# Expert down products as three products of rounded parts instead of one full-precision product

**Profiler page.** The page is one execution under the profiler, slowest core; times in us unless marked ns, Lnnn a source line. Parts: engine busy times, 40 slices in busy tenths (PEclk is TensorE's granted clock), DMA queues, the critical chain, the costliest instruction groups (busy, mean ns, idle before and its releaser), DMA issues.

```text
span 2389.8 us, 32910 instructions
## 1 busy us (share of the span) xinstructions
PE 2214.7 (93%) x12072; PEld 1744.8 (73%) x12072; DVE 1463.3 (61%) x2711; ACT 1041.9 (44%) x1914; POOL 381.8 (16%) x346
## 2 busy tenths in 40 slices
PE   5999989999898998999899999988998989999997
PEld 3897777787677776777569878776966767777775
DVE  3737765735655945666656487666275578366664
ACT  3423333534455324566335333345344542346662
POOL 2002200000000331344200121000000024124440
PEclk8999999999998999999989999999899999999999
DMA  8232332232215554766732222320321266446652
GB/s 294 71 95 63 93 93 89 67 93 76 75 58 190 196 227 171 284 242 240 249 128 88 86 64 89 124 76 27 111 80 58 80 216 246 178 170 248 247 191 112
DMA packets 192317, 333.71 MB, mean 140 GB/s; under 512 B 30624, under 2 KB 149280, under 8 KB 175904
## 3 DMA queue, kind: packets, MB, share of 16 engines
q1 hardware_dynamic: 169376, 305.33, 37.5%
q0 software_dynamic: 19296, 19.98, 2.6%
q10 hardware_dynamic: 3488, 6.30, 0.7%
HBM read 352.48 MB, written 51.38 MB: 169 GB/s over the span
## 4 chain that ended last, share of the span: by engine, by line
PE 73%; DVE 13%; ACT 5%; issue 4%; DMA 3%; SPq 1%; POOL 0%; ACTq 0%; POOLq 0%; DVEq 0%
PE ps L826 68%; PE ps L824 5%; DVE spare L1971 2%; DVE ring_rounded L1989 2%; DVE ssq L2124 1%; DVE nmax L2181 1%; DMA SQKV<-gate_logits 1%; ACT WH_rounded L1510 1%; DMA ring<-in_w_in 1%; DMA Y<-in_ada_w 1%; DVE SC L2530 1%; DVE ps L2178 1%; ACT SC L1638 1%; DVE X L2601 0%; DVE DQK L2126 0%
## 5 line engine op out<-in xcount | busy, mean ns | idle before, releaser
L826 PE MATMUL ps<-X_rounded,WH_rounded 128*128 128x512 f32 x768 | 340.1, 443 | 16.9 <-ACT CM L1562 6.5
L1989 DVE TENSOR_TENSOR ring_rounded<-ring,WH_rounded 128x512 fp32r<-128x512 f32 (+2 forms) x190 | 232.4, 1231 | 183.2 <-ACT WH_rounded L1510 183.0
L826 PE MATMUL ps<-H_rounded,WH_rounded 128*128 128x512 f32 x768 | 305.1, 397 | 6.0 <-DVE SC L2530 6.0
L826 PE MATMUL ps<-X_rounded,ring_rounded 128*128 128x512 f32 x768 | 304.7, 397 | 0.0
L826 PE MATMUL ps<-WH_rounded,X_rounded 128*128 128x256 f32 (+1 forms) x960 | 279.1, 291 | 17.5 <-issue 16.5
L826 PE MATMUL ps<-ring_rounded,X_rounded 128*128 128x256 f32 (+1 forms) x960 | 276.4, 288 | 0.0
L826 PE MATMUL ps<-WH_rounded,H_rounded 128*128 128x256 f32 (+1 forms) x960 | 276.1, 288 | 0.0
L1510 ACT ACTIVATE WH_rounded<-ring 128x512 fp32r<-128x512 f32 (+2 forms) x190 | 195.4, 1038 | 156.7 <-PE ps L826 99.5
L2866 POOL TENSOR_TENSOR M<-M,SC 128x512 f32<-128x512 f32 x48 | 82.9, 1737 | 1053.1 <-DVE SC L2530 1053.1
L826 PEld LDWEIGHTS ps<-X_rounded,WH_rounded 128*128 128x128 f32 x768 | 147.1, 192 | 88.5 <-issue 41.0
L826 PEld LDWEIGHTS ps<-WH_rounded,X_rounded 128*128 128x128 f32 x960 | 189.6, 198 | 21.2 <-issue 19.6
(11 more groups left out here) (388 smaller groups left out, 4557.7 us busy)
## 6 DMA issues: line engine op xcount, KB each, us to landing
ring<-in_w_in SPq DMA_DIRECT2D x272, 256.0 KB, 4.0
ring<-in_ada_w SPq DMA_DIRECT2D x80, 256.0 KB, 4.7
Y<-in_moe_w_down SPq DMA_DIRECT2D x18, 1024.0 KB, 6.9
ring<-in_w_branch SPq DMA_DIRECT2D x64, 256.0 KB, 5.1
ring<-in_moe_w_down SPq DMA_DIRECT2D x14, 1024.0 KB, 6.3
TM<-in_ada_w SPq DMA_DIRECT2D x12, 1024.0 KB, 10.3
DQK<-in_ada_w SPq DMA_DIRECT2D x12, 1024.0 KB, 9.2
gate_logits<-CM SPq DMA_DIRECT2D x44, 256.0 KB, 2.8
```

Of the source, the lines that this page charges most:

```text
L826: ins = nc.tensor.matmul(o, lhsT, rhs, start=start, stop=stop)
L1989: ins = v.tensor_tensor(low[j][:, at:at + size], ring[:, j, at:at + size], high[i][:, at:at + size].bitcast(F32), ALU.subtract)
```

**Timings so far.**

- time, median of 3 runs: 2391.28 us (2387.17 to 2393.78)
- the profiled execution's own time: 2391.41 us
- its span: 2389.8 us
- PE busy (matmul): 2214.7 us, 93%
- PE weight load busy: 1744.8 us, 73%
- DVE (VectorE) busy: 1463.3 us, 61%
- ACT (ScalarE) busy: 1041.9 us, 44%
- POOL (GpSimd) busy: 381.8 us, 16%
- chain that ended last: PE 73%, DVE 13%, ACT 5%, issue 4%, DMA 3%

**Computes.**

```python
D_MODEL, SEQ, DEPTH, N_EXPERTS, TOP_K, D_FF_EXPERT = 1024, 512, 2, 16, 2, 256

def moe(h, router_w, router_bias, w_gate, w_up, w_down):
    ...
    _, e_idx = lax.top_k(jnp.where(in_grp, sel, -jnp.inf), TOP_K)
    ...
    hid = jax.nn.silu(jnp.einsum('bsd,edf->bsef', h, w_gate)) * jnp.einsum('bsd,edf->bsef', h, w_up)
    return jnp.einsum('bsef,bse,efd->bsd', hid, combine.astype(h.dtype), w_down)

for l in range(DEPTH):
    ...
    h2 = modulate(rmsnorm(x, norm_ffn[l]), sh2, sc2)
    x = x + gt2[:, None, :] * moe(h2, router_w, router_bias, moe_w_gate[l], moe_w_up[l], moe_w_down[l])
```

**Patch.** The down weights of a block are split too. ScalarE copies them, rounded, into one buffer (`down_hi`, in four parts of 512 columns); GpSimd writes the low parts of the first three in place over the weights (or into the rounded view of the same place), VectorE that of the fourth. The hidden values get a high part from ScalarE's copy out of PSUM, and a low part by one more VectorE subtraction. The down product is then three matmuls of type fp32r where one of type float32 was, and it waits for all of these parts. On GpSimd the three subtractions stand behind the scatter and the indirect weight fetches of the same step.

```diff
+        hidden_r = rounded("SC", 4 * S, 2 * FF)
+        hidden_hi, hidden_lo = heads(hidden_r[:, 0:FF], 2), heads(hidden_r[:, FF:2 * FF], 2)
+        down_hi = rounded("SQKV", D, SLOT)
+        down_lo = [Y_r[:, 2 * SLOT:3 * SLOT], Y_r[:, 3 * SLOT:4 * SLOT], low[2], low[3]]
...
                 def down(j):
-                    s = (3 * j + 2) % SLOTS
-                    w = heads(experts[s], 2)
-                    eng.wait_ge(hidden_copied, p.so_far(hidden_copied))
-                    if SEQ[j] < NE:
-                        eng.wait_ge(place_loaded[s], p.next(place_loaded[s], 16))
+                    w = heads(down_hi, 2), heads(down_lo[j % AHEAD], 2)
+                    eng.wait_ge(act_ready, p.next(act_ready, 2))
+                    eng.wait_ge(down_low, p.next(down_low, 3))
                     for f in range(2):
                         if j:
                             eng.wait_ge(y_ready[f], p.so_far(y_ready[f]))
                         for k in range(2):
-                            ins = mm(bank((6, 1)[f]), hidden_T[:, k], w[:, k, f * 512:(f + 1) * 512], k == 0, k == 1,
-                                     last=k == 1)
+                            ins = three(bank((6, 1)[f]), (hidden_hi[:, k], hidden_lo[:, k]),
+                                        [x[:, k, f * 512:(f + 1) * 512] for x in w], k == 0, k == 1)
...
@@ ScalarE @@
+                def down_split(j):
+                    at = (3 * j + 2) % SLOTS
+                    if SEQ[j] < NE:
+                        eng.wait_ge(place_loaded[at], p.next(place_loaded[at], 16))
+                    if j:
+                        eng.wait_ge(down_done[1], p.next(down_done[1]))
+                    else:
+                        eng.wait_ge(h_stored, p.next(h_stored, 16 * NT))
+                    for q in range(4):
+                        part = slice(q * 512, (q + 1) * 512)
+                        sem = down_high if q < 3 else act_high
+                        act(down_hi[:, part], experts[at][:, part], ACT.Copy).then_inc(sem, p.gives(sem))
...
                         eng.wait_ge(hidden_turned, p.next(hidden_turned))
-                        act(hidden_T, bank3(3, 2, P), ACT.Copy).then_inc(hidden_copied, p.gives(hidden_copied))
+                        act(hidden_hi, bank3(3, 2, P), ACT.Copy).then_inc(act_high, p.gives(act_high))
+                        down_split(j)
...
@@ VectorE, end of step j @@
+                    if j < BLOCKS:
+                        eng.wait_ge(act_high, p.next(act_high))
+                        v.tensor_tensor(hidden_lo, bank3(3, 2, P), hidden_hi.bitcast(F32), ALU.subtract).then_inc(
+                            act_ready, p.gives(act_ready))
+                        part = slice(3 * 512, SLOT)
+                        eng.wait_ge(act_high, p.next(act_high))
+                        v.tensor_tensor(down_lo[j % AHEAD][:, part], experts[(3 * j + 2) % SLOTS][:, part],
+                                        down_hi[:, part].bitcast(F32), ALU.subtract).then_inc(act_ready, p.gives(act_ready))
...
@@ GpSimd, end of step j, behind gather(j + 2), scatter(j - 1) and over_expert @@
+                    for q in range(3 if j < BLOCKS else 0):
+                        part = slice(q * 512, (q + 1) * 512)
+                        eng.wait_ge(down_high, p.next(down_high))
+                        eng.tensor_tensor(down_lo[j % AHEAD][:, part], experts[(3 * j + 2) % SLOTS][:, part],
+                                          down_hi[:, part].bitcast(F32), ALU.subtract).then_inc(down_low, p.gives(down_low))
```

More of the change, by code:

```diff
@@ L412, in build @@
          h_copied, h_stored,
-         routed, expert_used, silu_ready, hidden_turned, hidden_copied, first_scaled, mixed_used,
+         routed, expert_used, silu_ready, hidden_turned, down_high, down_low, first_scaled, mixed_used,
          scaled, summed, act_high, act_ready) = (signal(n) for n in (
@@ L421, in build @@
              "h_copied", "h_stored", "routed", "expert_used", "silu_ready", "hidden_turned",
-             "hidden_copied", "first_scaled", "mixed_used", "scaled", "summed", "act_high", "act_ready"))
+             "down_high", "down_low", "first_scaled", "mixed_used", "scaled", "summed", "act_high", "act_ready"))
         waited = signal("waited")
@@ L554, in build @@
         hidden = [sc[:, i * S + FF:(i + 1) * S] for i in range(2)]
-        hidden_T = heads(sc[:, 4 * S:4 * S + FF], 2)
+        hidden_r = rounded("SC", 4 * S, 2 * FF)
+        hidden_hi, hidden_lo = heads(hidden_r[:, 0:FF], 2), heads(hidden_r[:, FF:2 * FF], 2)
+        down_hi = rounded("SQKV", D, SLOT)
+        down_lo = [Y_r[:, 2 * SLOT:3 * SLOT], Y_r[:, 3 * SLOT:4 * SLOT], low[2], low[3]]
         y_rows = flat(CM[:, :, :])[:, 0:D], spare[:, 0:D]
@@ L1421, in hidden_turn @@
                     eng.wait_ge(hidden_ready[i], p.so_far(hidden_ready[i]))
-                    if j:
-                        eng.wait_ge(hidden_copied, p.so_far(hidden_copied))
                     for k in range(2):
@@ L1426, in hidden_turn @@
                     ins.then_inc(hidden_turned, p.gives(hidden_turned))
-                    p.mark(hidden_copied)
                 def down(j):
-                    s = (3 * j + 2) % SLOTS
-                    w = heads(experts[s], 2)
-                    eng.wait_ge(hidden_copied, p.so_far(hidden_copied))
-                    if SEQ[j] < NE:
-                        eng.wait_ge(place_loaded[s], p.next(place_loaded[s], 16))
+                    w = heads(down_hi, 2), heads(down_lo[j % AHEAD], 2)
+                    eng.wait_ge(act_ready, p.next(act_ready, 2))
+                    eng.wait_ge(down_low, p.next(down_low, 3))
                     for f in range(2):
@@ L1886, in pair_high @@
                             act_high, p.gives(act_high))
-                for i in (0, 1):
+                def down_split(j):
[10 more added lines that the diff above has]
+                        act(down_hi[:, part], experts[at][:, part], ACT.Copy).then_inc(sem, p.gives(sem))
+                for i in (0, 1, 2, 5):
                     p.mark(place_loaded[i], 16 * (l == 0))
@@ L1910, in _ @@
                         eng.wait_ge(hidden_turned, p.next(hidden_turned))
-                        act(hidden_T, bank3(3, 2, P), ACT.Copy).then_inc(hidden_copied, p.gives(hidden_copied))
+                        act(hidden_hi, bank3(3, 2, P), ACT.Copy).then_inc(act_high, p.gives(act_high))
+                        down_split(j)
+                p.mark(down_done[1])
                 for k in range(2):
```

**Estimate beforehand.** The prediction took a loop from one down product to the next, through GpSimd's scatter, fetches and subtractions, as the bound: 22 us for blocks and 47 us for fetches per layer, 139 us in two layers, 2391 + 139 = 2530 us, range 2475 to 2585.

**After the run.** Change in run time: +7.5%.

The changed kernel takes 2569.15 us (median of 4 runs, 2565.52 to 2577.62) against 2389.23 us for the kernel before: a ratio of 1.0754, 95% interval 1.0726 to 1.0782, slower by 180 us. The profiled execution took 2568.12 us, its span is 2566.4 us.

The account below looks back on a forecast made before the run.

Parts of the forecast that it names:

- 0.70 us per block to win from fp32r matmuls: Expert stage, down product on TensorE: 2.74 us instead of 3.44 if nothing else bound, saving 32 us over 46 blocks.
- ScalarE's copies and VectorE's two extra subtractions run beside this and are shorter.: Expert stage: this added work was taken to overlap the loop from down to down without lengthening it; no cost was added.
- A loop through down, scatter and GpSimd's subtractions: Expert stage: down waits for GpSimd's subtractions, they for the previous block's scatter, it for that block's down; 11.0 against 10.03 us.
- the forecast's own sum: Loop per block: down 2.74, to scatter 1.76, scatter 1.04, three subtractions 5.21, hand-overs about 0.25; together 11.0 us.
- The rival that the forecast named: GpSimd's subtractions far faster, fitting with issues before down; TensorE stays the limit, 2359 us; chance of faster 0.07.
- Fetches of extra blocks' weights: GpSimd's issues in the loop: 1.94 us plus 0.31 us gap each, 21 per layer, 47 us per layer; TensorE waits.

**Why the prediction was right in its sum and wrong in its main term.**

The change makes the kernel slower by 180 us, 2389 to 2569 us, and the main cause is that GpSimd's new subtractions keep VectorE from working. Both engines then read two operands from SBUF, and a VectorE subtraction that takes 1.22 us takes up to 5.51 us when it meets GpSimd's three. With those three replaced by fills about as long, which read nothing, and the waits kept, the kernel took 2449.3 us: 120 us of the loss go with the subtractions' reading. With GpSimd's part left out altogether it took 2377.0 us, so another 72 us are TensorE waiting in line for GpSimd. What is left is a gain of 13 us against the kernel before.

The split is approximate. It is that of taking the costs away in this order; where both meet in one block they hide part of each other. The run with fills had its own measurements of the kernel before beside it, 2383.8 us; by ratios to the kernel before, the two parts are 116 and 76 us. The 120 us also hold what VectorE does to GpSimd: a GpSimd subtraction took up to 2.27 us, and over the two expert stages GpSimd was busy 341 us in the changed kernel and 298 us with fills. And they hold a price in TensorE's clock: for the same products it was busy 481 us in the changed kernel at a granted clock of 0.91 and 0.90, 435 us with fills at 0.97, and 416 us without GpSimd's part at 1.00. How much of that reached the total was not separated.

The forecast was 2530 us, slower, with a range up to 2585 us, so time and direction held. Point by point:

- **TensorE was said to be the limit of the expert stage, with 0.70 us per block to win from fp32r matmuls.** The limit was right. With nothing of the work on GpSimd, the down product took 2.85 us instead of 3.44, so 0.59 us, and every second block gave it back, because TensorE then waited for VectorE's low parts of the gathered rows (0.34 us idle in one such block). The term was 32 us and measured 13.
- **"ScalarE's copies and VectorE's two extra subtractions run beside this and are shorter."** This step failed, and it held the main cause. VectorE was taken to be independent of GpSimd. In the two expert stages VectorE was busy 474 us with the same 216 instructions per layer that took 335 us without GpSimd's subtractions: 139 us, 3.2 us for each of the 44 blocks. Nor do these instructions run beside a loop; they close one of their own. From one turning of hidden values to the next TensorE needs VectorE's product of the hidden values, which comes behind the held subtractions, and those come behind ScalarE's rounded copies, which follow the turning. In the block looked at, with one fetch, that is 13.16 us, of which 4.27 us are hold. Without the hold this loop takes 8.9 us, an estimate from those two numbers, and TensorE's own work 9.4 us, so only some 0.5 us of the hold is hidden. Blocks without a fetch mostly take 12.6 to 13.0 us.
- **A loop through down, scatter and GpSimd's subtractions was said to cost 11.0 us in every block.** The loop exists but binds only where fetches lie in it. With fills in the place of the subtractions, blocks without a fetch took 9.4 to 9.7 us, not 11.0. The term that was mis-sized is the subtraction: 1.74 us was taken from the adding up of the experts' results on GpSimd, and here three took 3.74 us, 1.25 each. With the fills' 3.62 us and a down product of 2.85 us the forecast's own sum gives 9.5 us, level with TensorE. The 45 us that the sum took from this loop were not there. The rival that the forecast named, subtractions short enough that TensorE stays the limit, came true for this loop, but its 2359 us didn't, as it had neither the hold nor the wait behind the fetches in it.
- **Fetches of extra blocks' weights were said to lie in TensorE's way, 94 us in all.** The mechanism held, and the size was near: 72 us between the kernel with fills and the one without GpSimd's part. Each issue had been put at 1.94 us; with the fills the 42 took 1.24 us on average. With fills, blocks behind one fetch take 11.1 us and behind two 12.5 to 14.1 us, against 9.4 to 9.7. Part of that is TensorE's clock: after a wait of 2.67 us it stood at 0.51 for 3.3 us, and the stretch took 4.85 us instead of 3.27.

So 139 us were forecast: 94 for the fetches, and 45 for a loop that already had the faster matmuls in it. The runs give 120 for the hold and 72 for the wait in line, less 13 won, near 180. That the total came within 40 us is luck: a term that wasn't seen replaced one that wasn't there.

The Trainium skill has the rule, in SBUF — State Buffer, section "Who interferes with whom": a VectorE instruction with two SBUF inputs contends with a GpSimd instruction that reads SBUF, and not with one that only writes it. The runs here agree: 5.51 us against subtractions, 1.23 us at most against fills. For VectorE's two-port modes, the same page of the Trainium skill has whichever engine issues first keep the shared ports for the whole instruction while the other blocks. With two-operand subtractions it went otherwise here: VectorE's instruction lasted from 1176.54 to 1182.04, GpSimd's three from 1177.20 to 1180.94. VectorE had started 0.66 us ahead and was held all the same, through three GpSimd instructions; what follows them, 1.10 us, is about one whole subtraction. In 30 of the 44 blocks one VectorE subtraction was held through all three, whether it started before GpSimd's first or up to 0.66 us behind it; in ten of them it was that of the fourth part of the down weights. In the other 14, most of them blocks with two fetches, the engines took turns, and four VectorE subtractions took 5.73 us where one was lengthened and 7.87 us where three were:

```profile
1202.45 5.73 DVE L2731 TENSOR_TENSOR Y_rounded<-Y,WH_rounded 128x1024 fp32r<-128x1024 f32 x4 [0.26 <-ACT WH_rounded L1883]
1205.72 4.83 POOL L2962 TENSOR_TENSOR ring_rounded<-ring,SQKV_rounded 128x512 fp32r<-128x512 f32 x3
```

Why they take turns in one case and not in the other was not found. In the first, the held instruction began after VectorE had stood idle for 0.26 us, and GpSimd's subtractions began during it; in the second VectorE was running one subtraction after another when GpSimd's began.

The order on GpSimd matters for both costs: with the three subtractions ahead of scatter and fetches the kernel took 2449.2 us. That run doesn't say how the 120 us it wins divide, as it takes away waits and part of the hold together, and adds a wait for gathered rows (3.66 us in one block).

That the work itself isn't too much is shown by giving all four subtractions to VectorE: 2379.9 us, 0.44% faster than before (0.28% to 0.60%).

**What to carry to other kernels.**

An idle GpSimd is not free room for two-operand arithmetic: while it reads SBUF, VectorE's instructions with two SBUF operands can stand still, so its time has to be added to VectorE's, and here the slower engine took 3.74 us for what cost VectorE 1.8 us. Before moving work there, look at VectorE's slack in that stage: with idle subtractions added to the kernel before, VectorE was held for 1.0 us per block, had about 3 us idle in each, and the kernel lost 9 us (6 us by the ratio); in the change it was held for 3.2 us per block in a loop with 0.5 us of slack, and some 120 us went with it. And look at what stands ahead of work that TensorE waits for: behind an engine's issues of transfers that work cost 72 us here.

**What the runs showed of the hardware that wasn't expected.**

- One VectorE subtraction was held through three GpSimd instructions in a row: up to 5.51 us instead of 1.22 us for 1024 columns, up to 4.98 us instead of 0.69 us for 512. That it started first, by 0.66 us, did not help. VectorE instructions with one operand in PSUM were not held: 0.41 us for 256 columns, in the middle of 5.08 us of GpSimd's subtractions (idle ones, added to the kernel before) and without any.
- GpSimd's subtraction of 512 columns from SBUF took 1.25 us where 1.74 us had been read from another stage; held behind VectorE's it took up to 2.27 us.
- The hold differs with the order in which the two engines' work meets: on average 3.2 us per block in the change, 1.8 us with GpSimd's work moved ahead, 1.0 us with idle subtractions in the kernel before.
- A wait of TensorE of 2.67 us was followed by 3.3 us at a granted clock of 0.51, its lower level (1.2 GHz); the down product and the turning behind it took 4.85 us instead of 3.27 us. In the changed kernel the clock fell behind shorter waits too: after idle times of 1.78 and 0.69 us in each of two blocks running it stood at 0.50 for 5.3 us, in gate and up products.

```profile
1199.67:1205.00 5.33, 5.33 (x13) 4.17 (x14) 4.12 (x6) 5.33 (x8) 3.31 (x3) 0.50 0.70 241
```
